# Gate and up of a 16-expert layer computed as three rounded products, in halves of a weight piece

**Trace summary.** One profiled execution on the slowest core, in us unless ns is written; L12 is line 12 of the kernel. 1 busy time (PEld: TensorE's weight loads), 2 busy tenths in 40 slices (PEclk: granted clock), 3 DMA queues, 4 the chain that ended last, 5 costly groups with the idle time before them and its releaser, 6 DMA issues.

```text
span 1595.1 us, 15722 instructions
## 1 busy us (share of the span) xinstructions
PE 1408.6 (88%) x5700; PEld 962.2 (60%) x5700; DVE 690.8 (43%) x1273; ACT 522.3 (33%) x923; POOL 117.8 (7%) x134
## 2 busy tenths in 40 slices
PE   4999889788989999999669999879795999999990
PEld 3788655676745555555358875558672555555550
DVE  4535368533533333333263534872343333333325
ACT  3332355324313232222344223641340223333322
POOL 1000012100000000000130001120000000000002
PEclk9999978799899999999979996879896999999995
DMA  8431000031379999997562200000424899999914
GB/s 294 165 120 50 4 1 1 27 138 74 117 264 352 357 356 355 356 355 290 201 206 106 80 27 1 1 1 1 159 109 183 318 361 362 360 353 359 350 74 184
DMA packets 52845, 297.90 MB, mean 187 GB/s; under 512 B 8848, under 2 KB 11952, under 8 KB 39216
## 3 DMA queue, kind: packets, MB, share of 16 engines
q1 hardware_dynamic: 32192, 243.28, 40.2%
q0 software_dynamic: 8944, 32.93, 6.0%
q10 hardware_dynamic: 11648, 20.91, 3.4%
HBM read 272.98 MB, written 24.12 MB: 186 GB/s over the span
## 4 chain that ended last, share of the span: by engine, by line
PE 80%; DVE 10%; ACT 4%; issue 2%; DMA 1%; POOL 1%; ACTq 0%; POOLq 0%; DVEq 0%
PE bank L1388 70%; PE bank L1563 3%; PE bank L1722 2%; DVE st L916 2%; PE bank L1745 1%; PE bank L1401 1%; PE bank L1553 1%; DVE X L1373 1%; DVE st L913 1%; PE bank L1643 1%; POOL work L497 1%; PE bank L1587 1%; DVE hT L916 1%; DVE xn L913 1%; DVE X L916 1%
## 5 line engine op out<-in xcount | busy, mean ns | idle before, releaser
L1388 PE MATMUL bank<-ring,work 128*128 128x512 f32 (+1 forms) x1184 | 513.3, 586 | 7.1 <-DVE work L916 3.5
L1388 PEld LDWEIGHTS bank<-ring,work 128*128 128x128 f32 x1184 | 223.1, 192 | 248.5 <-issue 243.3
L1388 PE MATMUL bank<-ring_r,split_r 128*128 128x512 f32 (+1 forms) x1344 | 290.0, 377 | 3.8 <-DVE split_r L938 3.7
L1388 PEld LDWEIGHTS bank<-ring_r,split_r 128*128 128x128 f32 x1344 | 239.8, 189 | 50.5 <-issue 3.2
L916 DVE TENSOR_TENSOR split_r<-ring,split_r 128x2048 fp32r<-128x2048 f32 x60 | 134.8, 2288 | 212.5 <-ACT split_r L847 212.5
L1388 PE MATMUL bank<-split_r 128*128 128x512 f32 x720 | 172.2, 395 | 0.0
L1388 PEld LDWEIGHTS bank<-split_r 128*128 128x128 f32 x720 | 133.2, 188 | 27.6 <-issue 1.0
L916 DVE TENSOR_TENSOR work<-bank,gains 128x512 f32<-128x512 f32 x64 | 43.9, 687 | 202.9 <-PE bank L1722 202.9
L847 ACT ACTIVATE split_r<-ring 128x2048 fp32r<-128x2048 f32 x60 | 111.3, 1903 | 22.6 <-ACT work L863 17.3
L916 DVE TENSOR_TENSOR ring_r<-ring,ring_r 128x2048 fp32r<-128x2048 f32 (+1 forms) x28 | 59.9, 2140 | 124.7 <-ACT ring_r L659 124.5
L856 ACT ACTIVATE work<-bank 128x512 f32<-128x512 f32 x32 | 19.2, 599 | 264.4 <-PE bank L1388 264.4
(11 more groups left out here) (227 smaller groups left out, 1452.7 us busy)
## 6 DMA issues: line engine op xcount, KB each, us to landing
ring<-in_w_gate SPq DMA_DIRECT2D x32, 2048.0 KB, 9.4
ring<-in_w_up SPq DMA_DIRECT2D x32, 2048.0 KB, 8.6
ring<-in_w_down SPq DMA_DIRECT2D x32, 2048.0 KB, 15.1
ring<-in_w_in SPq DMA_DIRECT2D x10, 2048.0 KB, 10.6
y_dram<-work ACTq DMA_DIRECT2D x32, 512.0 KB, 9.5
ring<-in_w_out SPq DMA_DIRECT2D x4, 2048.0 KB, 8.6
xn_dram<-xn POOLq DMA_DIRECT2D x2, 2048.0 KB, 13.7
X<-in_x SPq DMA_DIRECT2D x4, 512.0 KB, 7.8
```

The source lines that it names most:

```text
L1388: return nc.tensor.matmul(o, w, v, start=first, stop=last)
```

**Old kernel.**

| what | value |
|---|---|
| median of 3 runs | 1597.5 us (1595.71 to 1600.07) |
| span of the profiled execution | 1595.1 us |
| TensorE busy (PE) | 1408.6 us, 88% |
| VectorE busy (DVE) | 690.8 us, 43% |
| ScalarE busy (ACT) | 522.3 us, 33% |
| mean granted TensorE clock | 0.916 of full speed |
| HBM read, written | 272.98 MB, 24.12 MB |

**Reference program.**

```python
def hierarchical_moe(h, w_group, b_group, w_router, b_router, w_gate, w_up, w_down):
    ...   # gates: top-1 of 4 groups, then top-2 of its 4 experts
    y = jnp.zeros_like(h)
    for e in range(N_EXPERTS):                       # 16
        act = jax.nn.silu(h @ w_gate[e]) * (h @ w_up[e])
        y = y + gates[..., e:e + 1] * (act @ w_down[e])
    return y

def reference(...):
    for l in range(DEPTH):                           # 2
        h = rmsnorm(x, norm_mix[l])
        ...                                          # three token mixers, one output projection
        x = x + mix @ w_out[l]
        x = x + memory_cross_attention(rmsnorm(x, norm_cross[l]), rmsnorm(mem, norm_mem[l]), ...)
        x = x + hierarchical_moe(rmsnorm(x, norm_ffn[l]), ...)
    return rmsnorm(x, norm_final)
# SEQ 512, D_MODEL 1024, D_EXPERT 512, float32
```

**Change tried.** Each weight piece of gate, up and down is now handled as two halves. ScalarE writes the rounded half to one of four buffers (`w_hi_buf`), VectorE writes the remainder back over the half in its ring slot, and TensorE makes three rounded products of it; the slot is free only after those products. The gathered rows are split into high and low likewise on eviction. The norm weights are multiplied into the rows before they are stored, so the evictions after the transposes are plain. The positions needed for the combination are computed after the first weight halves have been split, and TensorE waits for `over_ready` instead of `pos_ready`. Cut to its core:

```diff
-        with nc.sbuf_tensor("ring_r", [P, SLOTS, PW], F32R) as ring_r:
-            pass
-        ring = sb("ring", [P, SLOTS, PW])
+        with ExitStack() as views:
+            ring_r = [views.enter_context(nc.sbuf_tensor(f"ring_r{i}", [P, PW], F32R)) for i in range(SLOTS)]
+        ring = [sb(f"ring{i}", [P, PW]) for i in range(SLOTS)]
...
-        down_r = (split_r[:, 0:PW], split_r[:, C * S + WORK:C * S + WORK + PW])
+        HB = PW // 2
+        w_hi_buf = [split_r[:, a:a + HB] for a in (C * S + WORK, C * S + WORK + HB, 0, HB)]
         actT_r = split_r[:, C * S + 9216:C * S + 11264].rearrange("p (s w n) -> p s w n", s=2, w=2)
+        xgT_r = split_r[:, C * S + 2048:C * S + 6144].rearrange("p (s w n) -> p s w n", s=2, w=2)
...
+        def half_of(l, a, j):
+
+            p = down_piece(l, a) if j >= 4 else expert_piece(l) + (3 * a - 1 if a else 0) + j // 2
+            r = slice(j % 2 * HB, j % 2 * HB + HB)
+            return p, ring[slot(p)][:, r], ring_r[slot(p)][:, r], w_hi_buf[(2 * a + j) % 4]
+
+        def nth(k, a, j):
+
+            if a == 0:
+                return j + 1
+            if a == E:
+                return 6 * E - 5 + j
+            return 12 * k + 6 * a + j - 1
...
-                released[x_:x_ + 2] = [gate_done(l, 1), gate_up(l, 1)]
+                released[x_:x_ + 2] = [e_used(l, nth(0, 0, 1)), e_used(l, nth(0, 0, 3))]
                 for i in range(1, E):
-                    released[x_ + 3 * i - 1:x_ + 3 * i + 2] = [gate_done(l, i + 1), gate_up(l, i + 1), d_lo(l, 2 * i)]
-                released[x_ + 3 * E - 1] = down(l, 2 * E)
+                    released[x_ + 3 * i - 1:x_ + 3 * i + 2] = [e_used(l, nth(0, i, j)) for j in (1, 3, 5)]
+                released[x_ + 3 * E - 1] = e_used(l, 6 * E)
...
+                pool.wait_ge(*g_out(l, 7))
+                pool.dma_start(rows[:, 0:D], norm_ffn[l].partition_broadcast(P)).then_inc(gain_loaded.sem, 16)
...
+                if name == "ffn":
+                    done(act, nc.scalar.activation(hT[:, 4:8, t * P:(t + 1) * P], bank[b][:, :].rearrange("p (c s) -> p c s", c=4),
+                                                   ACT.Copy), norm_act[name])
+                    return
...
+                def weights_high(k, a, j):
+
+                    p, w, _, hi = half_of(l, a, j)
+                    if j % 2 == 0:
+                        wait_piece(act, p, k)
+                    if a and j >= 4:
+                        act.wait_ge(*e_used(l, nth(k, a, j - 4) if a < E else nth(0, E - 1, j - 2)))
+                    elif a == 1:
+                        act.wait_ge(*e_used(l, nth(0, 0, j + 2 if j < 2 else j - 2)))
+                    elif a:
+                        act.wait_ge(*e_used(l, nth(k, a - 1, j + 2)))
+                    nc.scalar.activation(hi, w, ACT.Copy).then_inc(e_hi.sem, 1)
+
+                def rows_high(k, a, half):
+
+                    act.wait_ge(*xg_tp(l, 2 * (2 * k + a) + half + 1))
+                    nc.scalar.activation(xgT_r[:, a % 2, 0, 512 * half:512 * half + 512], bank[6][:, :], ACT.Copy).then_inc(xg_hi.sem, 1)
+
+                act.wait_ge(*xn_stored(l, 1))
+                weights_high(0, 0, 0)
+                weights_high(0, 0, 1)
...
-                def moe_step(k, a, gu=True, dn=True):
+                def moe_step(k, a, gu=True, dn=True, nx=True):
                     i = 2 * k + a
-                    if dn and gu:
-                        p = down_piece(l, a)
-                        wait_piece(act, p, k)
-                        if a >= 2:
-                            act.wait_ge(*down(l, 2 * i - 2))
-                        for n in range(2):
-                            r = slice(n * PW // 2, (n + 1) * PW // 2)
-                            nc.scalar.activation(down_r[0][:, r], piece(p)[:, r], ACT.Copy).then_inc(d_hi.sem, 1)
+                    if gu and dn:
+                        weights_high(k, a, 4)
+                        weights_high(k, a, 5)
+                    if gu:
+                        act.wait_ge(*e_used(l, nth(k, a, 1)))
+                        nc.scalar.activation(act_[:, a % 2, :], bank[2 * (a % 2)][:, :], ACT.Silu).then_inc(silu_done.sem, 1)
                     if dn:
                         act.wait_ge(*act_tp(l, i))
-                        o = actT_r[:, (a - 1) % 2, 0, :] if gu else actT[:, (a - 1) % 2, :]
-                        nc.scalar.activation(o, bank[7][:, :], ACT.Copy).then_inc(actT_out.sem, 1)
-                    if gu:
-                        act.wait_ge(*gate_up(l, i + 1))
-                        if a >= 2:
-                            act.wait_ge(*act_ready(l, i - 1))
-                        nc.scalar.activation(sg[:, a % 2, :], bank[2 * (a % 2)][:, :], ACT.Silu).then_inc(silu_done.sem, 1)
+                        nc.scalar.activation(actT_r[:, (a - 1) % 2, 0, :], bank[7][:, :], ACT.Copy).then_inc(actT_out.sem, 1)
+                    if nx:
+                        rows_high(k, a + 1, 0)
+                        weights_high(k, a + 1, 0)
+                        weights_high(k, a + 1, 1)
+                        rows_high(k, a + 1, 1)
+                        weights_high(k, a + 1, 2)
+                        weights_high(k, a + 1, 3)
+                    elif gu:
+                        weights_high(0, E, 4)
+                        weights_high(0, E, 5)
...
-                done(dve, scale_(xn[:, t, :], X[:, t, :], stat(SEED + t)), norm_xn[name])
+                if name == "ffn":
+                    if t == 0:
+                        dve.wait_ge(*gain_loaded(l, 1))
+                    done(dve, nc.vector.scalar_tensor_tensor(xn[:, t, :], X[:, t, :], stat(SEED + t), rows[:, 0:D], ALU.mult, ALU.mult),
+                         norm_xn[name])
+                else:
+                    done(dve, scale_(xn[:, t, :], X[:, t, :], stat(SEED + t)), norm_xn[name])
...
+                step(nc.vector.reduce_max(stat(228), bank[1][:, T * E:T * E + E], AX.X))
+                done(dve, scale_(over[:, :], stat(228), float(P), None, ALU.is_gt), over_ready)
+                if l + 1 < DEPTH:
+                    memory_values(l + 1)
+
+                def weights_low(k, a, j):
+
+                    _, w, lo, hi = half_of(l, a, j)
+                    dve.wait_ge(*e_hi(l, nth(k, a, j)))
+                    tt(lo, w, hi.bitcast(F32), ALU.subtract).then_inc(e_lo.sem, 1)
+
+                def rows_low(k, a, half):
+
+                    dve.wait_ge(*xg_hi(l, 2 * (2 * k + a) + half + 1))
+                    r = slice(512 * half, 512 * half + 512)
+                    tt(xgT_r[:, a % 2, 1, r], bank[6][:, :], xgT_r[:, a % 2, 0, r].bitcast(F32), ALU.subtract).then_inc(xg_lo.sem, 1)
+
+                weights_low(0, 0, 0)
+                weights_low(0, 0, 1)
...
-                def moe_step(k, a, gu=True, xt=True):
+                    done(dve, tt(pos_y.rearrange("p (t k) -> p k t", k=2)[:, n, :], py, big, ALU.add), pos_ready if n else dve_step)
+
+                def moe_step(k, a, gu=True, nx=True):
                     i = 2 * k + a
+                    if gu and a >= 1:
+                        weights_low(k, a, 4)
+                        weights_low(k, a, 5)
                     if a >= 1:
-                        p = down_piece(l, a)
-                        for n in range(2):
-                            r = slice(n * PW // 2, (n + 1) * PW // 2)
-                            dve.wait_ge(*d_hi(l, 2 * i - 1 + n))
-                            tt(down_r[1][:, r], piece(p)[:, r], down_r[0][:, r].bitcast(F32), ALU.subtract).then_inc(d_lo.sem, 1)
                         s = (a - 1) % 2
                         dve.wait_ge(*actT_out(l, i))
                         tt(actT_r[:, s, 1, :], bank[7][:, :], actT_r[:, s, 0, :].bitcast(F32), ALU.subtract).then_inc(actT_lo.sem, 1)
-                    if xt:
-                        for half in range(2):
-                            dve.wait_ge(*xg_tp(l, 2 * (i + 1) + half + 1))
-                            evac_rows(half, (a + 1) % 2).then_inc(xg_out.sem, 1)
+                    if nx:
+                        rows_low(k, a + 1, 0)
+                        weights_low(k, a + 1, 0)
                     if gu:
                         s, b = a % 2, 2 * (a % 2)
                         dve.wait_ge(*silu_done(l, i + 1))
-                        if a >= 2:
-                            dve.wait_ge(*act_tp(l, i - 1))
-                        tt(act_[:, s, :], sg[:, s, :], bank[b + 1][:, :]).then_inc(act_ready.sem, 1)
-
-                dve.wait_ge(*xn_stored(l, 1))
-                moe_step(0, -1, gu=False)
+                        dve.wait_ge(*e_used(l, nth(k, a, 3)))
+                        tt(act_[:, s, :], act_[:, s, :], bank[b + 1][:, :]).then_inc(act_ready.sem, 1)
+                    if nx:
+                        rows_low(k, a + 1, 1)
+                        weights_low(k, a + 1, 1)
+                        weights_low(k, a + 1, 2)
+                        weights_low(k, a + 1, 3)
```

(136 more changed lines are left out.)

33 lines of the change are left out of this document (18 added, 15 removed).

**Outcome.** Change in run time: -4.5%.

| | before | after |
|---|---|---|
| median | 1597.5 us | 1523.95 us (1521.81 to 1527.04, 4 runs) |
| ratio, 95% interval | | 0.9547 (0.9527 to 0.9568) |
| span of the profiled execution | 1595.1 us | 1524.1 us |
| TensorE / VectorE / ScalarE busy | 1408.6 / 690.8 / 522.3 us | 1315.0 / 988.0 / 790.9 us |

The timeline of one expert step after, for the earlier trace rows: start us, us, engine, line, operation, count. L1848 is the transposes of the activation, once for each expert.

The account below looks back on a forecast made before the run. TensorE was taken to bound the expert stage, with the loads close behind. The sum was 1597.5 - 95 - 3 + 22 + 10 = 1531.5 us, predicted as 1532 us, range 1503 to 1564.

Parts of the forecast that it names:

- Gate and up: In each of 32 expert steps, 32 full-precision instructions (14.06 us) become 48 rounded ones (11.1 us), 3.0 us less: -95 us.
- Room on ScalarE and VectorE: Per expert, six halves instead of two: about 15 and 16.3 us with smaller work, under the 17.6 us TensorE wants.
- the feared 5 us for each step: Expert loop: if load, high half, low half and product can't overlap, about 5 us net each step, 1757 us; slower 0.05.
- The loads: Expert loop: 18.5 us of transfers for each expert exceed 17.6 us, charged 0.7 us for each step: +22 us.
- The start of the stages: Between lists and first gate product, three low halves of weights on VectorE, about 5 us for each layer: +10 us.
- The last down product: End of each layer's expert stage: rounded products cut it from 7.0 to 5.5 us, -3 us for both layers.
- The norm weights: Four row passes of a layer get some 0.4 us longer and the evictions shorter by as much: 0.

**Why the prediction was right on the time, and where a step of it failed.**

The main cause of the 73.6 us is that TensorE bounds the expert steps and has less to do in each. Three rounded matmuls take 0.68 us where one float32 product of the same size took two instructions of 0.43 us, 0.86 us, so one expert step fell from 20.57 to 17.79 us. The two layers have 28 full steps, 78 us. With the rounded products put alone into the kernel before, without any of the new splits, the step was 17.79 us as well, and the kernel took 1502.6 us. The Trainium skill, "FP8 and Floating Point Precision", section "TensorE Precision Notes", says that true float32 takes four passes through the array, high and low parts crossed. The trace agrees: 0.86 us is 3.8 times the 0.227 us of a rounded matmul, and three of four passes are what the changed kernel makes.

**Gate and up, -95 us predicted.** Right in kind, a little large: 48 matmuls were put at 0.231 us each against 2 x 7.03 us, 3.0 us for a step; the step lost 2.78 us. The 7.03 us runs to the modelled end of the last matmul and overlaps with what follows: from its start to the start of the transposes behind it such a product took 6.87 us. The two products between which the step was measured, at 599.87 and 620.44, are up products and not gate products as the prediction has it; the distance is the same.

**Room on ScalarE and VectorE.** Predicted about 15 and 16.3 us of a step; 14.2 and 16.0 us came, and in the settled loop TensorE never waits for them, so the slots held until TensorE has used them cost nothing there either: the chain of load, splits and product overlaps, and the feared 5 us for each step did not come. But "they fit" was nearer to failing than the busy times say. The place where TensorE waits for a low part had 0.5 us of margin (VectorE done at 611.38, TensorE there at 611.87). With a third of the gate and up matmuls taken out, that margin turned into a wait of about 3 us in each step (25.6 us in 8 waits), and the kernel became slower, 1542.9 us. With one of VectorE's low parts of down weights then moved behind those of the activation and the rows, it took 1466.3 us: VectorE's order, and not its load alone, had made the wait.

**The loads, +22 us predicted: this is the step that failed.** It took the DMA share of 0.90 at 355 GB/s as a fixed amount of transfer time, 18.5 us for an expert, which would not fit into 17.6 us. The rate was not at its limit: with the step at 17.79 us the same bytes moved at 411 to 415 GB/s, and TensorE did not wait. With 1 MB less to load for each expert the changed kernel took 1523.6 us in one execution, against 1524.0 us; the loads cost 0 us, not 22. In the kernel with two products and VectorE reordered they went up to 427 GB/s. The Trainium skill, "DMA: Bandwidth & Descriptors", section "Where 436 GB/s comes from", gives about 358 GB/s as what binds transfers between HBM and SBUF and 435 GB/s as the ceiling of the fabric. Here the measurement decides: 411 to 415 GB/s over 160 us, mostly reads from HBM, lie above the lower figure and under the upper one.

**The start of the stages, +10 us predicted.** +6.5 and +3.2 us came, 9.7 us, but the agreement is in part luck. The prediction charged 5 us in each layer to low halves of the weights alone. In layer 1 3.4 of the 6.5 us are VectorE's small operations for the positions of the outputs, which stood between the lists and the first low part of the rows; with them moved behind the splits the first product came 3.4 us earlier. In layer 2 the same move gained 0.6 us, as the gathered rows come only 4.8 us after the lists. What is left for the splits is 3.1 and 2.5 us.

**The last down product, -3 us predicted.** Nothing came. The product has fewer passes, but it starts after 1.97 us without work on TensorE, and its first matmuls run at the lower clock: 7.3 us against 7.1.

**The edges of the stage, left out of the prediction.** It counted 16 steps for each stage, 44.5 us at the measured 2.78 us; a stage lost 40.4 and 41.1 us. Only 14 are full steps, 39.0 us; the stretches ahead of them and behind them lost 0.9 and 0.5 us in layer 1, 1.5 and 0.5 us in layer 2. Ahead of the second expert's gate product TensorE waits 2.8 us for a split where it waited 0.9 us, and the granted clock then is 0.63 for 4.4 us: this product takes 7.2 us up to the transposes behind it, 5.5 us where the splits were absent. The first gate product of the stage runs in part at the lower clock in all of these kernels, before the change too. With the splits absent the same stages took 290.9 and 291.0 us instead of 295.1.

**The norm weights, 0 predicted.** A pass of VectorE over a tile of rows takes 1.28 us instead of 0.75, an eviction on ScalarE 0.60 instead of 1.14; the lists came 0.2 us earlier in layer 1, and from the last store to the lists of layer 2 it is 0.9 us more, how much of it by the norm weights is not shown.

The full steps, the edges of the stages, the starts and the rest are -77.9 - 3.6 + 9.7 + 0.9 = -70.9 us, the difference of the two spans (71.0 us) but for rounding; the medians lie 2.6 us further apart than these two executions. That the forecast of 1532 us was only 8 us too high is in part luck: 22 us of loads that were never paid stood against 16.5 us of gain that was forecast for the products and did not come (98 against 81.5).

**What to carry to other kernels.**

A DMA share below 1 at a low rate is no measure of how much transfer time the same bytes need: ask what rate they reach when the consumer is faster, here 411 to 415 instead of 355 GB/s. When one engine's work is split over two others, compare arrival times at each hand-over as well as busy times: here a lockstep loop with 0.5 us of margin turned shorter work on the bound engine into idle time and then into a lower clock. Before concluding that helpers are full, try the order of their work: one split moved behind two others took the kernel with two products from 1542.9 to 1466.3 us.

**What the runs showed of the hardware that was not expected.**

- Less work on TensorE made the kernel slower: 16 matmuls fewer for each expert (3.6 us) cost 19 us in all, in a single execution, since an idle stretch of 3.04 us was followed by matmuls of 0.43 instead of 0.227 us; the mean granted clock over 80 us was 0.85. Idle time alone did not set the clock: with VectorE's order changed TensorE was busy just as long in the same 80 us (67.34 against 67.22 us), in waits of at most 2.8 instead of 3.4 us, and the granted clock was 0.98.
- The DMA share does not grow in step with the rate: 0.93 at 358 GB/s, 1.00 at 411, 1.01 at 427.
- Clearing a 128x512 bank on VectorE took 0.69 us both with the norm weights multiplied in and as a plain copy; the multiply was free there.
